# The four gMLP mixing groups take their PSUM banks from the attention scores' half

**Profile.** One profiled execution on the slowest core, in us unless ns is written; L12 is line 12 of the kernel. 1 busy time (PEld: TensorE's weight loads), 2 busy tenths in 40 slices (PEclk: granted clock), 3 DMA queues, 4 the chain that ended last, 5 costly groups with the idle time before them and its releaser, 6 DMA issues.

```text
span 523.2 us, 10258 instructions; the slowest of 8 cores (517.5 to 523.2 us)
## 1 busy us (share of the span) xinstructions
PE 493.8 (94%) x3443; PEld 237.1 (45%) x3443; DVE 298.2 (57%) x432; ACT 336.0 (64%) x557; POOL 234.3 (45%) x270
## 2 busy tenths in 40 slices
PE   6798889999999999999999999999999999999992
PEld 2356345444454445444454445444454444544440
DVE  3865866564546465454655555455656546657573
ACT  4335677747687485956778387775859476766334
POOL 2101778350546425471355514472364774535222
PEclk8599999999999999999999999999999999999996
DMA  8999994910339622690329813390227103321025
GB/s 233 337 341 330 317 242 67 206 38 1 122 119 212 115 81 81 169 235 0 116 86 192 173 43 120 122 267 15 82 81 204 38 2 122 116 86 41 2 81 200
DMA packets 44019, 71.11 MB, mean 136 GB/s; under 512 B 27552, under 2 KB 27552, under 8 KB 43968
## 3 DMA queue, kind: packets, MB, share of 16 engines
q1 hardware_dynamic: 42480, 67.91, 45.1%
q0 software_dynamic: 1200, 2.25, 2.7%
q10 hardware_dynamic: 288, 0.31, 0.2%
HBM read 49.48 MB, written 16.78 MB: 127 GB/s over the span
## 4 chain that ended last, share of the span: by engine, by line
PE 81%; POOL 6%; ACT 4%; DVE 3%; issue 2%; DMA 2%; SPq 0%; POOLq 0%; ACTq 0%; DVEq 0%
PE pp L535 40%; PE pp L828 21%; PE pp L599 7%; PE pp L723 3%; PE pp L560 3%; PE pp L732 2%; DMA xa<-x 2%; POOL xe L780 2%; PE pp L584 1%; POOL xa L780 1%; POOL uT L651 1%; PE pp L680 1%; ACT zsT L545 1%; DVE mixT L657 1%; POOL w_out_bf L890 1%
## 5 line engine op out<-in xcount | busy, mean ns | idle before, releaser
L535 PE MATMUL pp<-xT,w_fm 128*128 128x512 bf16 x1088 | 250.0, 385 | 3.8 <-ACT xT L526 1.3
L535 PEld LDWEIGHTS pp<-xT,w_fm 128*128 128x128 bf16 x1088 | 105.4, 99 | 134.3 <-issue 19.5
L828 PE MATMUL pp<-w_out_bf,mixT 128*128 128x512 bf16 x512 | 118.2, 379 | 0.0
L780 POOL TENSOR_TENSOR xe<-xe,bout_sb 128x1024 f32<-128x1024 f32 x28 | 65.9, 2354 | 20.6 <-DVE xe L845 11.8
L828 PEld LDWEIGHTS pp<-w_out_bf,mixT 128*128 128x128 bf16 x512 | 47.7, 98 | 58.5 <-issue 4.0
L758 POOL TENSOR_TENSOR mixT<-LR,zaT 128x512 bf16<-128x512 f32 x28 | 32.4, 1157 | 58.8 <-DVE LR L754 54.8
L742 ACT ACTIVATE LR<-pp,esink 128x128 f32<-128x128 f32 x128 | 36.4, 368 | 27.0 <-PE pp L732 16.8
L599 PE MATMUL pp<-w_vs,xT 128*128 128x512 bf16 x224 | 49.8, 379 | 0.1
L845 DVE SCALAR_TENSOR_TENSOR xe<-xe,st_fr,gf_sb 128x1024 f32<-128x1024 f32 x28 | 36.0, 1284 | 24.3 <-POOL st_fr L843 12.7
L833 DVE TENSOR_TENSOR xe<-pp,xe 128x512 f32<-128x512 f32 x56 | 38.5, 687 | 18.8 <-PE pp L828 18.2
L545 ACT ACTIVATE zaT<-pp,pack_a_sb 128x512 bf16<-128x512 f32 x32 | 22.0, 687 | 42.3 <-PE pp L535 42.3
(11 more groups left out here) (91 smaller groups left out, 587.0 us busy)
## 6 DMA issues: line engine op xcount, KB each, us to landing
xa<-x SPq DMA_DIRECT2D x32, 512.0 KB, 6.2
xe<-x SPq DMA_DIRECT2D x28, 512.0 KB, 4.0
out<-xe SPq DMA_DIRECT2D x28, 512.0 KB, 2.8
xe<-w_in SPq DMA_DIRECT2D x12, 512.0 KB, 12.4
mixT<-w_in SPq DMA_DIRECT2D x10, 512.0 KB, 15.0
w_out_bf<-w_out POOLq DMA_DIRECT2D x8, 256.0 KB, 12.3
out<-xa SPq DMA_DIRECT2D x3, 512.0 KB, 3.0
LR<-sgu_wT SPq DMA_DIRECT2D x1, 512.0 KB, 16.7
```

Source lines behind the costliest of these rows:

```text
L535: ins = e.matmul(bank(h), lhsT=w_fm[:, FM.index(cb), k, :], rhs=xT[:, xb, k, :], start=(k == 0), stop=(k == 7))
L780: fn = lambda e: e.tensor_tensor(out=r[:, s, :], in0=r[:, s, :], in1=bout[:], op=ALU.add)
L828: ins = e.matmul(bank(h), lhsT=mixT[:, mb, ec, tt * 128:(tt + 1) * 128], rhs=w_out[:, ec, hf * 512:(hf + 1) * 512], start=(ec == 0), stop= ...
```

**Starting point.**

| What | Value |
| --- | --- |
| median of 3 runs | 522.33 us |
| profiled execution, its own time | 524.74 us |
| its span on the slowest core (core 1) | 523.2 us |
| spans of the 8 cores | 517.5 to 523.2 us |
| TensorE matmul (PE) busy | 493.8 us, 94% |
| VectorE (DVE) busy | 298.2 us, 57% |
| ScalarE (ACT) busy | 336.0 us, 64% |
| GpSimd (POOL) busy | 234.3 us, 45% |
| chain that ended last, share of PE | 81% |
| PE busy between 180 and 240 us | 59.64 of 60.00 us |
| PE busy between 60 and 120 us | 55.04 of 60.00 us |

**Reference program.**

```python
h = rmsnorm(x, norm_g[l])
proj = jnp.einsum('bsd,de->bse', h, w_in[l]) + b_in[l]          # 1024 -> 2816 columns
q, k, v, z_a, u_s, v_s, z_s = jnp.split(proj, split_points, axis=-1)
attn = banded_sink_attention(q, k, v, attn_sinks[l]) * jax.nn.silu(z_a)   # window 128, 8 heads, 2 kv heads
u_s, v_s = gelu(u_s), gelu(v_s)
# gMLP: v is layer-normed, cut into chunks of 128 positions and 8 channel groups of 64
mixed = einsum('hts,bcshd->bcthd', tril(w_s), layernorm(v_s)) + b_s
sgu = u_s * mixed * jax.nn.silu(z_s)
x = x + concat([attn, sgu]) @ w_out[l] + b_out[l]
return rmsnorm(x, final_norm_g)
```

**Modification.** The mixing groups get a class of their own, G, with up to four single banks, in the places 0 to 3. These are the banks of the scores. A mixing group can take any of the four that nobody owns; scores still need all four at once.

```diff
-    CAPS = {"S": 4, "V": 2, "P": 4}
-    PLACES = {"S": (0,), "V": (4, 6), "P": (6, 7, 5, 4)}
+    CAPS = {"S": 4, "V": 2, "P": 4, "G": 4}
+    PLACES = {"S": (0,), "V": (4, 6), "P": (6, 7, 5, 4), "G": (0, 1, 2, 3)}
...
         def mix_part(st):
             mb = st % 2
             for jj in range(4):
-                h = Bank("P")
+                h = Bank("G")
```

**Forecast.** TensorE bounds the kernel from the second stage on, so only its idle time can move the end: 522.3 - 2.5 (stops in stages 1 to 7) + 0.3 (first stage) = 520.1 us, 8 times in 10 between 518.6 and 522.2.

**Outcome.** The edit saved 0.56% of the run time.

The changed kernel takes 519.05 us (median of 9 runs) against 522.29 us for the kernel before (median of 9). The ratio is 0.9944, 95% interval 0.993 to 0.9957: about 2.9 to 3.2 us faster. The profiled execution took 519.93 us, with a span of 518.4 us on core 5, its slowest core. The profile before showed core 1.

The account below looks back on a forecast made before the run.

Parts of the forecast that it names:

- The main cause: Stages 1 to 7: TensorE's stop before the third mixing group goes when mixing uses banks 0 to 3; 2.5 us gained.
- 0.36 us are lost, 2.5 us in 7 stages: Wait of the third mixing group for ScalarE's last z_s readout: 0.36 us a stage, 2.5 us over stages 1 to 7.
- No new wait behind it: Stages 1 to 7: last mixing readout ends at 177.88 us, 1.9 us before the next scores need the banks.
- The first stage: Mixing slips behind most or all four attention blocks; net 0.3 us lost, between 1.2 gained and 2 lost.
- The sum: Whole kernel: 522.3 - 2.5 + 0.3 = 520.1 us.
- The counter-case: First stage: mixing holds four banks some 8 us, TensorE dry about 5 us; about 525 us; slower by over 0.2%: 0.12.

**Why the prediction was right, and what it missed.**

**The main cause, as predicted, with its size too small.** The prediction said that TensorE, which bounds the kernel, stops once around mixing in each of the stages 1 to 7, because the third mixing group has no free bank until ScalarE has read the last z_s projection out, and that mixing on the scores' idle banks takes this stop away. That is what makes the kernel faster. A stage in the middle of the kernel takes 58.87 us instead of 59.43 us. With mixing moved in stages 1 to 7 alone, every engine in the instruction order of before, the kernel took 518.9 us against 522.2. With the banks moved and the stop put back, such a stage took 59.43 us again. Moving only the third and fourth group gave 519.4 us, so it isn't the two further free banks.

The step that was mis-sized is "0.36 us are lost, 2.5 us in 7 stages". The stop costs 0.56 us, and seven of them 3.9 us. About 3.6 us of these were gained. At the start of the last stage TensorE waits for VectorE's readout of q (`qT`), and this wait grew from 0.29 to 0.56 us (on six cores; to 0.85 us with mixing moved in stages 1 to 7 alone), so that one of the seven stops gave back half of its price or nothing. The 0.36 us are the gap between the modelled end of one row and the start of the next. The starts in stage 2 say what is lost: before, from the first mixing matmul at 171.21 us to the next projection at 172.78 us, 1.57 us; after, 170.51 to 171.52 us, 1.01 us. Half of the block needs 0.51 us when work follows closely, but its row has a length of 0.64 us, since the last matmuls of a row run on under the next one. By this, 0.13 us ahead of the gap were lost too, and 0.06 us at the other break (172.21 + 0.51 = 172.72 against 172.78). The Trainium skill, page "Perfetto Trace Analysis", section "Tensor Engine Instruction (MATMUL, LD_WEIGHTS)", says that the end of a TensorE instruction is computed from its size and not observed; the trace agrees, in so far as only differences of starts add up to the measured period.

**No new wait behind it: right for the banks, not for the rest.** The prediction said that the mixing groups would have left the banks before the next scores need them. In stage 2 of the changed kernel the last mixing readout ends at 177.69 us and the scores on the same banks start at 180.26 us. But it put at nothing what a faster TensorE meets elsewhere. One such place is the wait for `qT` above. Another shows on core 5, the slowest of the profiled execution, and on no other core in full: GpSimd waits 0.85 us there for the transfer of `xe` at 340 us and 1.11 us at 399 us, and TensorE stands still for 0.28 and 0.54 us ahead of mixing, on the normed v (`vln`), and for 1.09 us on `qT`, in all 1.5 us more than on most other cores. Whether this comes in other executions isn't known.

**The first stage: right in what moves, wrong in the price.** The prediction had mixing lose against the scores and slip behind most of attention, for a net loss of 0.3 us. It did slip, from 70 to 86 us. But the first part of the kernel, up to the v projection of stage 2, takes 78.5 us on the mean of the cores where it takes 76.8 us when only the later stages are moved: 1.8 us lost (1.6 to 2.1 us by the two profiles of the kernel before, less the stop of stage 1). The missing step was that a new order brings the first output projection forward by some 7 us, to where its input has only just been written. TensorE stands still for 2.1 us ahead of it, and on 6 of 8 cores the granted clock is 0.50 (1.2 instead of 2.4 GHz) for 3.4 us behind it, in a stretch full of work. On the two cores without the half clock the part takes 77.0 and 77.2 us, so nearly all of the 1.8 us is its price. The kernel before has a half clock of the same length some 25 us earlier, on 4 and 7 of 8 cores in its two profiles, but there TensorE has waits behind it, and it costs about 0.3 us. In the kernel with only stage 0 moved, five cores had the late one and three hadn't, at the same stop, and differed by 1.5 us in this part. With that move alone the kernel is slower, 523.45 us. The Trainium skill, page "TensorE: Matmul & The Clock Gate", section "Part 1: The HAM clock gate", names 1.2 GHz as the clock of an idle engine; the trace agrees, with 0.50 behind a stop. What fills the last microsecond of the stop, in which the profile shows nothing that TensorE waited for, is open, and so is why the same stop brings the half clock on some cores only.

**The end: not in the prediction.** From the last matmul to the last ScalarE operation it is 3.97 us instead of 5.33 us on all cores, since a row of 0.55 us power operations on GpSimd isn't stretched to 1.4 us any more. In the kernels before and after, the instructions of VectorE, ScalarE and GpSimd through the whole of the last stage are the same, with the same waits, and the VectorE operation next to the first of them starts at the same distance from the last output projections to 0.01 us (507.06 - 490.39 = 16.67 us before, 504.19 - 487.51 = 16.68 us after). Some VectorE operations further ahead are shifted against that start, by 0.35 us at most, but the last two before it are level again. Neither the stop nor the moved banks bring it: with mixing moved in stages 1 to 7 the end takes 5.34 us, with mixing moved in stage 0 alone 3.97 us. Four profiles, two of them of the kernel before, have 5.33 to 5.35 us on 8 of 8 cores, three have 3.97 to 3.98 us on 8 of 8, and nothing lies between. The 5.33 us go with the instruction order of before on all engines, the 3.97 us with the two other orders that the scheduler made. It belongs to the program, then, and not to chance, but by which part of it is open. The Trainium skill, page "SBUF — State Buffer", section "SBUF: two separate sides", says that VectorE and GpSimd share a pair of ports under an exclusive lock, and that a VectorE operation with two inputs in SBUF and a GpSimd operation that reads SBUF block each other, whoever comes first. The long operations fit: before, the first of them starts 0.26 us behind the VectorE product of two SBUF tiles at 507.06 us, after, 0.05 us ahead of it. The other direction doesn't show: that VectorE operation takes 1.23 us after and 1.22 us before. No run here took the lock away, so it isn't shown.

**The sum.** Predicted: -2.5 + 0.3 = -2.2 us, 520.1 us. By the traces: -3.6 (stops: 0.6 in stage 1 and 367.2 - 364.2 = 3.0 behind it) + 1.8 (first stage) - 1.4 (end) = -3.2 us; measured -3.2 us, by the ratio -2.9 us with an interval of -2.2 to -3.7 us. The 1.5 us that the first stage cost above the forecast and the 1.4 us of the end, which nobody forecast, nearly cancel. That the time came out within 1.1 us of the forecast is luck in so far.

**The counter-case didn't come.** The prediction's way to a slower kernel was that mixing would hold the four banks for 8 us against attention in stage 0. The scores won them, and mixing came behind the scores of all four blocks.

**What to carry to other kernels.**

On an engine that is busy all the time, price a stop by the starts of the instructions around it, with the stop and without; the idle time that a row reports left out a third of it here. Before multiplying by the number of stages, look for the next wait behind each: in one of the seven stages here TensorE only came earlier to another wait. A pool of buffers that an engine shares between short and long holders costs little in space and a stop per stage; look for a pool that lies idle in that phase, and move only the holder that stops, in the stages where it stops. Where a scheduler makes the order, compare the first stages and the end of the run separately from the steady ones: there the same edit lost 1.8 us and gained 1.4 us that had nothing to do with its purpose. A stretch of half clock has no fixed price either: it cost about 0.3 us where TensorE had waits anyway, and 1.5 us where it was full of work.

**What the runs showed of the hardware that I had not expected.**

A granted clock of 0.81 in TensorE's records, for 4.3 to 5.1 us at a time, on all four cores of one die and none of the other (164, 223, 283 and 344 us on core 2; the first of these on cores 2 and 3 alone), at full work; the same kernel had none of it in another execution. In such a profile the stages are 60.2 us long instead of 59.43, and comparing its slowest core with another kernel's overstates the gain (523.2 - 518.4 = 4.8 us against 3.2). The Trainium skill, page "TensorE: Matmul & The Clock Gate", section "Seeing it yourself", in its note on the peak-current limiter, says that this limiter sets a whole die to 13/16. The 0.81 agrees with the value, and three of the four stretches agree with the reach. The page also says that the limiter holds while the load lasts; here the load lasted, and the clock came back after 5.1 us at the latest.

The same stop of 2.1 us at the same instruction brought the half clock on some cores of an execution and not on others (5 of 8 and 6 of 8), so a single core's profile can show or hide 1.5 us. The half clock behind the wait for `Cmat` in the kernel before came on 4 of 8 cores in one execution and on 7 of 8 in another.
